# Norms of GDN's queries and keys under the last projection block, and two modulation blocks moved behind the attention loop

**Profiler page.** The page is one execution under the profiler, slowest core; times in us unless marked ns, Lnnn a source line. Parts: engine busy times, 40 slices in busy tenths (PEclk is TensorE's granted clock), DMA queues, the critical chain, the costliest instruction groups (busy, mean ns, idle before and its releaser), DMA issues.

```text
span 2213.4 us, 57553 instructions
## 1 busy us (share of the span) xinstructions
PE 2087.2 (94%) x26602; PEld 1446.8 (65%) x26602; DVE 453.1 (20%) x1051; ACT 400.9 (18%) x912; POOL 159.4 (7%) x234
## 2 busy tenths in 40 slices
PE   6999789899999999999988898999999999999997
PEld 2575458744444444445655587899688898988785
DVE  1056435611000000011554254200000000000000
ACT  3013543312000000001144232450000001000000
POOL 0002036210000000000010450000000000000000
PEclk8999889989999999999998899999999999999998
DMA  9222440062222222222333602499999999999995
GB/s 346 56 69 74 154 153 4 4 178 70 77 78 79 80 77 69 77 73 58 86 91 129 154 4 60 167 351 368 352 359 354 364 335 348 368 348 364 340 362 206
DMA packets 216213, 402.98 MB, mean 182 GB/s; under 512 B 12192, under 2 KB 82848, under 8 KB 215840
## 3 DMA queue, kind: packets, MB, share of 16 engines
q1 hardware_dynamic: 215968, 399.23, 52.8%
HBM read 398.13 MB, written 1.05 MB: 180 GB/s over the span
## 4 chain that ended last, share of the span: by engine, by line
PE 90%; DMA 3%; ACT 3%; DVE 2%; issue 2%; SPq 0%; DVEq 0%; ACTq 0%
PE ps L1181 19%; PE ps L1043 14%; PE ps L1238 10%; PE ps L623 7%; PE ps L1062 7%; PE ps L619 4%; PE ps L1002 4%; DMA ring<-in_w_mod 2%; PE ps L558 2%; PE ps L816 2%; PE ps L1187 2%; PE ps L834 2%; PE ps L827 1%; PE ps L1209 1%; PE ps L574 1%
## 5 line engine op out<-in xcount | busy, mean ns | idle before, releaser
L1181 PE MATMUL ps<-ring,arena 128*32 128x256 f32 x7936 | 448.2, 379 | 1.9 <-issue 1.8
L1181 PEld LDWEIGHTS ps<-ring,arena 128*32 128x32 f32 x7936 | 362.3, 110 | 67.0 <-issue 6.9
L1043 PE MATMUL ps<-aT,ring 128*128 128x512 f32 x704 | 302.7, 593 | 3.4 <-ACT aT L1349 3.4
L1043 PEld LDWEIGHTS ps<-aT,ring 128*128 128x128 f32 x704 | 133.4, 190 | 172.6 <-issue 170.6
L1238 PE MATMUL ps<-ring,arena 128*32 128x256 f32 x4224 | 232.8, 379 | 0.0
L1238 PEld LDWEIGHTS ps<-ring,arena 128*32 128x32 f32 x4224 | 192.8, 110 | 33.7
L623 PE MATMUL ps<-aT,ring 128*128 128x512 f32 (+1 forms) x448 | 171.5, 541 | 6.0 <-ACT aT L1349 5.9
L1062 PE MATMUL ps<-arena,ring 128*128 128x512 f32 x352 | 151.3, 592 | 1.6 <-DVE arena L2079 1.6
L2060 DVE SCALAR_TENSOR_TENSOR hT<-ps,mcol,hT 128x256 f32<-128x256 f32 x104 | 43.6, 478 | 517.4 <-PE ps L1152 316.7
L623 PEld LDWEIGHTS ps<-aT,ring 128*128 128x128 f32 x448 | 85.5, 193 | 89.3 <-issue 81.3
L1062 PEld LDWEIGHTS ps<-arena,ring 128*128 128x128 f32 x352 | 66.8, 190 | 86.1 <-issue 83.7
(11 more groups left out here) (245 smaller groups left out, 2020.9 us busy)
## 6 DMA issues: line engine op xcount, KB each, us to landing
ring<-in_moe_gu SPq DMA_DIRECT2D x352, 512.0 KB, 6.6
ring<-in_moe_down SPq DMA_DIRECT2D x176, 512.0 KB, 6.2
ring<-in_w_mod SPq DMA_DIRECT2D x96, 512.0 KB, 7.0
ring<-in_w_in SPq DMA_DIRECT2D x44, 512.0 KB, 3.8
ring<-in_ffn_gu SPq DMA_DIRECT2D x44, 512.0 KB, 3.5
ring<-in_ffn_down SPq DMA_DIRECT2D x22, 512.0 KB, 3.6
ring<-in_w_out SPq DMA_DIRECT2D x8, 512.0 KB, 12.0
ring<-in_w_out SPq DMA_DIRECT2D x16, 256.0 KB, 11.6
```

The costliest lines, as they stand in the source:

```text
L1043: mm = pe.matmul(ps[banks[2 * u + x]][:, :], w[:, k4, P * x:P * x + P], aT[:, k, :], start=(k == 0), stop=(k == KD - 1))
L1181: mm = pe.matmul(out, x, ring[:, s[0]:s[0] + 2, c0:c0 + P], start=first, stop=(k == KD - 1), skip_group_check=True)
```

**Old kernel.**

- time, median of 3: 2203.99 us (2203.31 to 2204.79)
- profiled execution: time, span: 2215.16 us, 2213.4 us
- TensorE busy: 2087.2 us, 94% of the span
- VectorE, ScalarE, GpSimd busy: 453.1, 400.9, 159.4 us
- read from HBM: 398.13 MB, 180 GB/s over the span
- modulation matmuls (L558), all: 70.4 us busy; 31.3 us idle ahead of them, 31.2 of it for the ring

**Task.**

```python
m_lat = silu(c) @ w_mod[layer] + b_mod[layer]
m_ctx = silu(c_ctx) @ w_mod[layer] + b_mod[layer]
sh1, sc1, g1, sh2, sc2, g2 = split(m_lat, 6)
a = modulate(rmsnorm(h, norm_mix[layer]), sh1, sc1)
p = split_cols(a @ w_in[layer])
...
# gated DeltaNet (GDN): 4 heads of 64, bidirectional, chunks of 64 tokens
qkv = silu(centred_dwconv(concat([q, k, v]), conv_w))
q = l2norm(to_heads(q, 4)) * 64 ** -0.5      # x * rsqrt(sum(x * x) + eps)
k = l2norm(to_heads(k, 4))
...
# 8-head attention with 2 key heads, rmsnorm of q and k, axial rotary on latent tokens
# gated linear attention (GLA): 4 heads, chunked
y = concat([gla, gdn, att]) @ w_out[layer]
h = h + g1 * y
h = h + g2 * ffn(modulate(rmsnorm(h, norm_ffn[layer]), sh2, sc2))   # layer 1: top-2 of 8 experts
```

**Patch.** Three things are edited. `attention` keeps two modulation blocks (4 and 5, written to banks 0 and 1) and `gdn` has six (6 to 11). In `attention`, block 4 and then the key transposes (`gdn_keys`) stand first, then the tiles' transposes, on banks 6 and 7 in place of 2 and 3, with block 5 between the second and third tile. On ScalarE the norms follow block 9 of the projections (`SUMS_AFTER` is 9, blocks count from 0), with a table of functions loaded before and after them; VectorE's products with the norms move from `attention` to the end of `projections`. The order of the ring's loads is unchanged.

```diff
--- before.py
+++ after.py
@@ -214,7 +214,7 @@
 SCATTER_BANK = (2, 3, 4, 5)
 
 
-MOD_PLACES = {"attention": (0, 4, 8, 6, 5), "gdn": (0, 8, 12, 0, 2), "gla": (1, 0, 4, 0, 2)}
+MOD_PLACES = {"attention": (0, 4, 6, 0, 5), "gdn": (0, 6, 12, 0, 2), "gla": (1, 0, 4, 0, 2)}
 TILE_ORDER = [[0, 1, 2, 3], [1, 0, 3, 2]]
 CHUNK_ORDER = [[0, 1, 2, 3, 4, 5, 6, 7], [3, 2, 1, 0, 7, 6, 5, 4]]
 
@@ -579,7 +579,7 @@
                 turn_row(last - 1, bank).then_inc(S["modT_psum"], 1)
                 G.filled(bank, "mod")
 
-            def early_modulation(layer, place, part=slice(0, 4)):
+            def early_modulation(layer, place, part=slice(0, 6)):
                 ahead, first, last, pair, bank = MOD_PLACES[place]
                 if layer + ahead < LAYERS:
                     modulation(first + part.start, first + part.stop, first, bank, pair)
@@ -692,26 +692,27 @@
                     G.filled(2 + tile % 2, "kvtok")
 
             def attention(layer):
+                early_modulation(layer, "attention", slice(0, 1))
+                gdn_keys(layer)
                 for i in range(TILES):
                     if i == 2:
-                        early_modulation(layer, "attention")
+                        early_modulation(layer, "attention", slice(1, 2))
                     if i < TILES - 1:
                         pe.wait_ge(S["qk"], G.next("qk"))
                     else:
                         pe.wait_ge(S["qk_last"], G.next("qk_last"))
                     if layer == 0 or i >= 2:
-                        pe.wait_ge(*G.emptied(2 + i % 2))
+                        pe.wait_ge(*G.emptied(6 + i % 2))
                         for hh in range(4):
                             q = att[:, i, 2 * hh:2 * hh + 2, :]
-                            mm = pe.transpose(ps[2 + i % 2][:, P * hh:P * hh + P], q, ident)
+                            mm = pe.transpose(ps[6 + i % 2][:, P * hh:P * hh + P], q, ident)
                         mm.then_inc(S["qT_psum"], 1)
-                        G.filled(2 + i % 2, "qT")
+                        G.filled(6 + i % 2, "qT")
                     pe.wait_ge(*G.emptied(4))
                     mm = pe.transpose(ps[4][:, 0:P], att[:, i, 8:10, :], ident)
                     mm.then_inc(S["kT_psum"], 1)
                     G.filled(4, "kT")
                 early_end(layer, "attention")
-                gdn_keys(layer)
                 pe.wait_ge(S["qT"], G.now("qT"))
                 pe.wait_ge(S["kT"], G.now("kT"))
                 pairs = att_pairs(layer)
@@ -1406,6 +1407,16 @@
                         exponentials(3)
                     if n == CONVD_AFTER:
                         convolved(layer)
+                    if n == SUMS_AFTER:
+                        qk_norms(layer)
+                        silus()
+                logs()
+                sc.wait_ge(S["gate_f"], G.next("gate_f"))
+                sc.wait_ge(S["gscan_psum"], G.next("gscan_psum"))
+                act_(eg[:, :, :, :].rearrange("p a b c -> p (a b c)"), ps[1][:, 0:64], ACT.Exp).then_inc(
+                    S["eg"], G.up("eg"))
+
+            def qk_norms(layer):
                 logs()
                 for c, bank in zip(QK_ORDER, QK_BANKS):
                     sc.wait_ge(S["qk_ss_psum"], G.next("qk_ss_psum"))
@@ -1413,10 +1424,6 @@
                     act_(crn[:, c, t0:], ps[bank][:, t0:], ACT.Ln, bias=eps).then_inc(S["act_step"], G.up("act_step"))
                     sc.wait_ge(S["act_step"], G.now("act_step"))
                     act_(crn[:, c, t0:], crn[:, c, t0:], ACT.Exp, scale=-0.5).then_inc(S["qk_rn"], G.up("qk_rn"))
-                sc.wait_ge(S["gate_f"], G.next("gate_f"))
-                sc.wait_ge(S["gscan_psum"], G.next("gscan_psum"))
-                act_(eg[:, :, :, :].rearrange("p a b c -> p (a b c)"), ps[1][:, 0:64], ACT.Exp).then_inc(
-                    S["eg"], G.up("eg"))
 
             def log_part(n):
                 w = gw_[n % 2]
@@ -1463,14 +1470,14 @@
                     sc.copy(kvtok[:, tile, :], ps[2 + tile % 2][:, :]).then_inc(S["kvtok"], G.up("kvtok"))
 
             def attention(layer):
+                early_row(layer, "attention", 0)
+                gdn_keys(layer)
                 for i in range(TILES):
                     if i == 2:
-                        for n in range(4):
-                            early_row(layer, "attention", n)
+                        early_row(layer, "attention", 1)
                     sc.wait_ge(S["kT_psum"], G.next("kT_psum"))
                     t = slice(P * i, P * i + P)
                     sc.copy(kT[:, t], ps[4][:, 0:P]).then_inc(S["kT"], G.up("kT"))
-                gdn_keys(layer)
                 pairs = att_pairs(layer)
                 for j in range(len(pairs) + 2):
                     if j < len(pairs):
@@ -1494,7 +1501,7 @@
                     pt, xv, xk, kd_, qg_ = slot(d, i)
                     one_, two, rec = 2 * d, 2 * d + 1, 4 + 2 * d
                     if (kind, d, i) == ("first", 0, 0):
-                        for n in range(4):
+                        for n in range(6):
                             early_row(layer, "gdn", n)
                     if kind == "decay":
                         sc.wait_ge(S["dec_psum"], G.next("dec_psum"))
@@ -1912,10 +1920,9 @@
                     if layer == 0 or i >= 2:
                         v.wait_ge(S["qT_psum"], G.next("qT_psum"))
 
-                        ts(qT[:, :, P * i:P * i + P], ps[2 + i % 2][:, :].rearrange("p (a b) -> p a b", a=4),
+                        ts(qT[:, :, P * i:P * i + P], ps[6 + i % 2][:, :].rearrange("p (a b) -> p a b", a=4),
                            HD ** -0.5, None, ALU.mult).then_inc(S["qT"], G.up("qT"))
                 early_columns(layer, "attention")
-                gdn_keys(layer)
                 pairs = att_pairs(layer)
 
                 for j in range(len(pairs) + 4):
```

**Estimate beforehand.** Each layer's mixer was taken as one dependent chain on TensorE where the change acts. Minus 43 us before the attention loop plus 26 before GDN's solves gave about 17 us less than 2204: 2187 us, range 2180 to 2198.

**After the run.** Faster: a run takes 1.4% less time than it did.

The changed kernel takes 2174.01 us (median of 4 runs, 2166.61 to 2176.54) against 2204.39 us; the ratio is 0.9856, 95% interval 0.983 to 0.9882. The profiled execution of the changed kernel has a span of 2164.8 us, 48.6 us less than that before. Those two single executions differ by more than the medians do, so what follows is read by stretch, not by span.

The account below looks back on a forecast made before the run.

Parts of the forecast that it names:

- TensorE no longer waits for the norms, nor for the ring ahead of the attention loop: Between projections and first scores: norms run on ScalarE under the last projection block, ending that wait; ring not waited for.
- the eight transfers of the two blocks left in front: Ahead of the attention loop: the two remaining blocks' eight transfers fit in the eleven ring slots, so no ring wait.
- The time left ahead of the attention loop: Loop starts 15 to 16 us after the projections, saving about 19 us in layer 0, 22 to 25 in layer 1.
- The cost of the two blocks ahead of the solves: In GDN, two more blocks wait for ring transfers: at least 12 us, at most 16, taken as 13 per layer.
- The rival: Late transfers at the pace of freed slots, 16 us a layer; ScalarE stalls leave 11 saved; 2214 us; slower given 0.04.

**Why the prediction was wrong: right in kind, both terms of the sum mis-sized.**

The forecast was 17 us less (2187 us), as the difference of two terms: 43 us saved ahead of the attention loop over both layers, and 26 us paid ahead of GDN's triangular solves. The measured 2174.01 us is 30 us less than the 2204.39 of the kernel before, and in the profiles of before and after the two terms are 49.4 and 17.6 us.

- **The main cause.** The largest part of the gain is that ScalarE takes the norms of GDN's queries and keys under the last projection block, and that VectorE's products with them follow there. With these two moved alone the kernel took 2181.84 us, ratio 0.9897 (0.9855 to 0.9938), against 0.9856 for the whole change; the two stretches that the change touches, from the projections to the first scores and GDN's modulation, fell by 23.4 of the 31.8 us that the whole change takes out of them. Before, TensorE stood three times in layer 0 (3.1, 1.4 and 2.7 us), and what came behind ran in part at 1.2 GHz: 24 modulation matmuls took 4.09 us where 2.78 is their time at 2.4 GHz. The kernel before, layer 0, TensorE and then ScalarE and VectorE:

```profile
225.70 0.95 PE L706 MATMUL ps<-par,arena 128*128 128x128 f32 x4 [3.13 <-ACT arena L1415]
228.09 0.47 PE L710 MATMUL ps<-par,arena 128*128 128x128 f32 x1 [1.43 <-ACT arena L1415]
230.00 4.09 PE L558 MATMUL ps<-ring,par 128*32 128x512 f32 x24
253.44 3.52 PE L690 MATMUL ps<-par,arena 128*128 128x128 f32 x16 [2.69 <-DVE arena L1907]
```

```profile
221.81 0.60 ACT L1378 ACTIVATE arena<-ps 128x512 f32<-128x512 f32 x1 [16.08 <-PE ps L623]
...
228.64 0.63 ACT L1415 ACTIVATE arena<-arena 128x512 f32<-128x512 f32 x1
...
250.78 0.19 DVE L1699 TENSOR_TENSOR mcol<-ps,par 128x32 f32<-128x32 f32 x1 [0.29 <-PE ps L574]
250.89 1.28 DVE L1904 TENSOR_TENSOR arena<-arena 128x512 f32<-128x512 f32 x2
252.09 1.29 DVE L1907 SCALAR_TENSOR_TENSOR arena<-arena 128x512 f32<-128x512 f32 x2
```

- **Only two of these three waits were for the norms.** The transposes at 225.70 and 228.09 write PSUM banks 2 and 4, which hold the sums of squares until ScalarE has made the norms of them. The third wait, ahead of the key transposes, was for VectorE's products. The last norm was ready at 229.3, but in VectorE's program the products stood behind the bias of the modulation blocks (L1699), so they began at 250.9. That wait went because the products moved ahead of the modulation. No run parts it from the move of ScalarE's norms.
- **How much is the norms'** depends on what else has been changed. Added first, they are worth 23 us by the ratio (1.03%), and 23.4 us in the stretches. Taken back out of the changed kernel, with VectorE's products left at their new place, they cost 16 us (2190.01 us), and only 9.9 us in the stretches. Without them the new order on TensorE and the move of the blocks together gain 13 us by the ratio (0.9939). So the parts overlap: with block 4 ahead of the key transposes, TensorE has 2 us of work under the norms and then waits 5.2 us once. As differences between profiles of kernels that differ in that alone, the order adds 3.8 us to the early norms, and the move of the two blocks 4.6; neither is clear of the noise of the times. Part of the 23.4 us (4.7 us) fell in GDN's modulation, whose code isn't altered when the norms move alone.
- **TensorE no longer waits for the norms, nor for the ring ahead of the attention loop: right.** The products are ready 11 us before they are asked for in layer 0, and 2 us in layer 1. That the eight transfers of the two blocks left in front would be in the ring was right as well: nothing in that stretch waits for a transfer.
- **The time left ahead of the attention loop: the first term that was mis-sized.** I gave 15 to 16 us behind the projections (two blocks at 3, key transposes 4, query and key transposes of attention 4, turning rows into columns 1). Counted like that, from the end of the gate matmuls, the runs show 11.0 and 11.3. Key transposes take 2.3 us, the others 2.6, and the first block has no row to turn behind it and takes 1.9. The rows that give about 4 us are at the low clock (16 key transposes in 3.5 us before, where two rows of eight now span 2.5) or hold waits. The sum also took 24 us for layer 1, where 37 less 15 to 16 is 21 to 22: the slow clock of the old work was already in the 37. The stretch shrank by 49.4 us over both layers, 20.1 of them idle time and 29.3 TensorE's busy time. Two moved blocks a layer at 3.0 us are 12 us of the latter, so by this estimate about 17 us come from running the same work at 2.4 GHz throughout, where the granted clock was 0.76 and 0.65.
- **The cost of the two blocks ahead of the solves: the other term, off by more.** I took 13 us a layer, between "at least their transfers, 8 of 524 KB at 358 GB/s, 12 us" and "at most what those two took, 16 us". It measured 6.4 and 11.2 us between the profiles of before and after, both below the lower bound. Over three kernels with four blocks there the stretch averages 21.4 us over both layers, over three with six blocks (without the one with extra matmuls) 31.5: 10.1 us a layer. The mechanism was right, as eight extra matmuls per layer in those waits left the time at 2172.73 us. But where every block waits for its transfers, blocks start 5.4 us apart (388 GB/s), so two cost 10.8 us. The 358 GB/s was one window's; other windows of the same trace of before show 391 (240 to 250 us) and 399 (the row below). And the upper bound of 16 was the time from the third block's first matmul to the solve. It holds the last block's own work up to the solve, 8.2 us at 1.2 GHz, which is there once however many blocks stand in front, and a spacing of 8.0 us between the two blocks, where with the norms moved alone 5.9 and 5.8 us were measured. By the six-block average the two terms would give 49.4 less 20.2, 29 us, near the measured 30. The last block's first row in the kernel before, layer 0, and the window of 399 GB/s:

```profile
319.52 1.94 PE L558 MATMUL ps<-ring,par 128*32 128x512 f32 x8 [2.37 <-DMA ring<-in_w_mod]
```

```profile
315.00:320.00 5.00, 2.63 (x14) 0.63 (x17) 0.00 (x0) 0.58 (x1) 3.89 (x7) 0.50 1.05 399
```

- **The rival** that the late blocks cost 16 us a layer and that only 11 us are saved early found nothing: between the projections and the first scores no row waits longer than 1 us for ScalarE, and the granted clock is 1.00, in either layer.
- **What stays open.** With ScalarE's norms put back the kernel lost 16 us, of which the two stretches show 9.9. And the parts of the kernel that the change doesn't touch took 2094.8 us in the one profile before and 2078.0 in the one after (span less the two stretches of each layer), and 2080.8 to 2098.3 in the other profiles, in no order that follows the edits. I take that for the difference between single executions, not for an effect; it wasn't tested apart.

The Trainium skill, page "DMA: Bandwidth & Descriptors", section "Bandwidth", gives 358 GB/s as a core's share when both cores of a pair stream and higher figures (341 GB/s at 1 MB, 425 at 16 MB) when one streams alone. The 388 GB/s seen here, with one core at work, lies between the two figures for a core alone.

**What to carry to other kernels.**

A wait of the busiest engine costs more than its length where the engine's clock falls behind it, so look first for work of another engine that can run under the block before; here 5 us of norms fitted into the 16 us that ScalarE stood idle under the last block, and with them and VectorE's products moved alone the kernel took 1.03% less, about 23 us. Look at the reader of that work too: the products with the norms were late because of their place in VectorE's program, long after the norms were ready. Work behind a full ring is paid at the ring's rate: count the transfers beyond the ring's slots, times the spacing in a stretch where every block waits, and don't scale up a stretch that holds one block's own work at its end. And take sizes for the new stretch from rows at the clock that it will run at, without waits in them.

**What the runs showed of the hardware.**

- Where four transfers of 512 KB stand behind each block and every block waits, blocks start 5.3 to 5.6 us apart, so a transfer takes 1.35 us (388 GB/s). The first block that needed a transfer began later in the stretch, 7.1 us behind its start in layer 0 of the changed kernel (287.4 for 280.3) and 9.4 in layer 1 (1177.8 for 1168.4), with waits of 2.3 and 4.6 us in front of it.
- TensorE's granted clock was 0.76 over the 29.0 us of GDN's modulation in layer 0, with waits of 2.3, 0.7 and 1.7 us for transfers between its blocks, and 1.00 over 29.1 us once extra matmuls cut the first three waits to 0.4 or 0.5. I had not expected the clock to fall behind waits as short as these, nor that it would cost nothing: in layer 0 the transfers set the pace either way.
- ScalarE's table load took 1.28 us and stood 0.02 us from the activations on both sides of it.
- The same four-block code took 19.1 to 22.6 us in six stretches, and the same six-block code 29.0 to 33.6: a single profile sizes such a stretch to some 4 us, no better.
